# A hybrid MLA, mLSTM and expert trunk: router copies, places product, output weights and one z block are moved

## The edit

Four things. ScalarE makes all four copies of the transposed x in both routers (VectorE made the last), and loads its sigmoid table before the second tile's copies. The opening product of the second tile's second half is issued after the `places` products. The first parts of the attention output weights for the first half of the columns lie in the buffers of x and of the LayerNorm's scale and offset, those of the second half in the first 4096 words of the ring; so x and scales are loaded once the first half of the output product is done, and ring units 2 and 3 may be requested when the projections are done; the order of the first 16 units changes. In the mLSTM, z block 0 is issued inside the last rounds of the loop.

```diff
--- before.py
+++ after.py
@@ -130,10 +130,12 @@
 
         ring_at = aligned_base()
         ring = sb("ring", [P, RING * UNIT])
+        x_tok_at = aligned_base()
         x_tok = sb("x_tok", [P, TC, D])
         xT_at = aligned_base()
         xT = sb("xT", [P, DC, S])
         xT_r = rounded("xT_r", DC * S, xT_at)
+        ln_gb_at = aligned_base()
         ln_gb = sb("ln_gb", [P, 2, D])
         cols = sb("cols", [P, COLS])
         ident = sb("ident", [P, P])
@@ -331,7 +333,7 @@
 
         TURN_BANKS = ((4, 4), (4, 2), (4, 4))
 
-        XT_BY_ACT, XT_BY_DVE = (0, 3, 7), (0, 1, 5)
+        XT_BY_ACT, XT_BY_DVE = (0, 4, 8), (0, 0, 4)
         SCORES_BANK = ((7, 6), (2, 3))
         B_LOGITS_BANK = 4
         X_PARTS = 3
@@ -387,20 +389,19 @@
         C_SPLITS = 2 * (DC - WHOLE)
 
 
-        WO_PIECES = [slice(2 * q, 2 * q + 2) for q in range(HEADS - 1)] + [slice(2 * HEADS - 2, 2 * HEADS - 1),
-                                                                            slice(2 * HEADS - 1, 2 * HEADS)]
+        WO_PIECES = [slice(2 * q, 2 * q + 2) for q in range(HEADS)]
         wo_all = ring[:, W_O:W_O + HEADS * D]
         wo_lo = w_lo[:, W_O:W_O + HEADS * D]
-        wo_hi_last = rounded("wo_hi_last", 512, arena_at + 4 * A.sq_at)
-        assert (2 * HEADS - 1) * 512 <= W_UKV and A.sq_at >= A.pT_end
+        wo_hi_of = [rounded("wo_hi_in_x", TC * D, x_tok_at)[:, :], rounded("wo_hi_in_ln", 2 * D, ln_gb_at)[:, :],
+                    w_lo[:, 0:2 * D], w_lo[:, 2 * D:4 * D]]
+        assert 4 * D <= W_UQ
         A.oT_hi = xT_hi
         A.oT_lo = rounded("oT_lo", HEADS * S, arena_at + 4 * A.oT_at)[:, :].rearrange("p (k s) -> p k s", k=HEADS)
 
         def wo_hi(ps):
 
-            if ps.start == 2 * HEADS - 1:
-                return wo_hi_last[:, :]
-            return w_lo[:, ps.start * 512:ps.stop * 512]
+            n, at = divmod(ps.start, 4)
+            return wo_hi_of[n][:, at * 512:(at + ps.stop - ps.start) * 512]
 
 
         C_PARTS = ((slice(0, 256), 0), (slice(256, W_IN_COLS), 2))
@@ -454,8 +455,6 @@
             load(wuq, a["mla_uq"], "w_u_in")
             load(wukv, a["mla_ukv"], "w_u_in")
             load(wo, a["mla_o"], "w_o_in")
-            load(x_tok[:, :, :], a["x"].rearrange("(c p) d -> p c d", p=P), "x_in")
-            load(ln_gb[:, :, :], a["ln"][0].partition_broadcast(P), "ln_gb_in")
             for name, dst, src in (("small", router_w[:, :, :], a["router_w"]),
                                    ("small", router_b[:, :], a["router_b"].partition_broadcast(P)),
                                    ("small", A.wk_of_block, a["wk_of_block"]),
@@ -506,14 +505,18 @@
 
             def mla_region_free(u):
 
+                if u == 5:
+                    sp.wait_ge(sem("y_ready"), TC)
+                    load(x_tok[:, :, :], a["x"].rearrange("(c p) d -> p c d", p=P), "x_in")
+                    load(ln_gb[:, :, :], a["ln"][0].partition_broadcast(P), "ln_gb_in")
                 if u >= RING:
                     if u < RING + 2:
                         sp.wait_ge(sem("o_made"), HEADS)
                     return
                 begin, end = u * UNIT, (u + 1) * UNIT
-                if end > W_UKV and begin < W_O:
+                if end > W_UQ and begin < W_O:
                     sp.wait_ge(sem("proj_made"), len(PROJ))
-                if begin < W_UKV:
+                if begin < 4 * D:
                     sp.wait_ge(sem("y_ready"), 4)
                 if end > W_O and begin < W_O + HEADS * D:
                     sp.wait_ge(sem("y_ready"), 2 if end <= W_O + HEADS * D // 2 else 4)
@@ -521,7 +524,7 @@
                     sp.wait_ge(sem("gate_w_made"), 1)
 
 
-            extra = moe(0, mla_region_free, [10, 14, 15, 4, 12, 13, 11, 5, 6, 7, 0, 1, 2, 3, 8, 9])
+            extra = moe(0, mla_region_free, [10, 14, 15, 2, 3, 4, 12, 13, 5, 6, 11, 0, 1, 7, 8, 9])
 
             def mlstm_unit_used(u):
 
@@ -712,7 +715,7 @@
             def turned_x(n, t):
 
 
-                for j in range(2 if n == 1 else 2 - t):
+                for j in range(2):
                     act.wait_ge(sem("xT_made"), LN_STEPS * n + 2 * t + j + 1)
                     nc.scalar.copy((xT_hi if n == 1 else xT)[:, j * 4:j * 4 + 4, t * P:(t + 1) * P],
                                    bank[TURN_BANKS[n][t] + j][:, :].rearrange("p (k s) -> p k s", k=4)
@@ -809,6 +812,7 @@
                 nc.scalar.copy(E.x_hi[:, 0], x_tok[:, 0]).then_inc(sem("x_hi"), 1)
                 turned_x(2 * layer, 0)
                 rstd_root(2 * layer, 1)
+                own.did(nc.scalar.activation(act_stats[:, 5:6], eps[:, :], ACT.Sigmoid))
                 turned_x(2 * layer, 1)
                 for half in range(2):
                     hs = slice(half * 512, half * 512 + 512)
@@ -1023,16 +1027,9 @@
                 for t in range(TC):
                     for j in range(2):
                         at = (slice(None), slice(4 * j, 4 * j + 4), slice(t * P, (t + 1) * P))
-                        dve.wait_ge(sem("xT_by_act"), 3 + 2 * t + j + 1)
+                        dve.wait_ge(sem("xT_by_act"), XT_BY_ACT[1] + 2 * t + j + 1)
                         V.tensor_tensor(xT_lo[at], bank[TURN_BANKS[1][t] + j][:, :].rearrange("p (k s) -> p k s", k=4),
                                         xT_hi[at].bitcast(F32), ALU.subtract).then_inc(sem("xT_by_dve"), 1)
-
-            def turned_x(n):
-
-                dve.wait_ge(sem("xT_made"), LN_STEPS * (n + 1))
-                V.tensor_copy(xT[:, 4:, P:], bank[TURN_BANKS[n][1] + 1][:, :].rearrange("p (k s) -> p k s", k=4)
-                              ).then_inc(sem("xT_by_dve"), 1)
-
 
             for k in range(WHOLE, DC):
                 n = 2 * (k - WHOLE)
@@ -1169,7 +1166,6 @@
 
                     own.did(V.memset(E.full_rounds[:, r:r + 1], float(SLOTS * (r + 1)) if r < MAX_ROUNDS - 1 else FAR))
 
-                turned_x(2 * layer)
                 for half in range(2):
                     hs = slice(half * 512, half * 512 + 512)
                     dve.wait_ge(sem("x_hi"), layer * X_PARTS + 1 + half + 1)
@@ -1694,19 +1690,19 @@
                 turn_half(n, 1, 1, LN_NORM[n])
                 pe.wait_ge(sem("xT_by_act"), XT_BY_ACT[n] + 3)
                 logits(1, 0)
-                pe.wait_ge(sem("xT_by_dve"), XT_BY_DVE[n] + 1)
+                pe.wait_ge(sem("xT_by_act"), XT_BY_ACT[n] + 4)
                 logits(1, 1).then_inc(sem("scores"), 1)
                 pe.wait_ge(sem("ln_done"), n * LN_STEPS + 2 * TC)
                 start_sum(0, 1)
                 pe.wait_ge(sem("scores_by_act"), (layer + 1) * TC)
-                for half in range(2):
-                    start_sum(1, half)
+                start_sum(1, 0)
                 pe.wait_ge(sem("mask_ready"), layer + 1)
                 mm(bank[7][:, 0:16], before_bf[:, :], E.mask[:, 0], start=True, stop=True)
                 mm(bank[7][:, 16:32], before_bf[:, :], E.mask[:, 1], start=True, stop=False)
                 mm(bank[7][:, 16:32], ones_bf[:, :], E.mask[:, 0], start=False, stop=True)
                 mm(bank[7][:, 64:80], ones_bf[:, :], E.mask[:, 0], start=True, stop=False)
                 mm(bank[7][:, 64:80], ones_bf[:, :], E.mask[:, 1], start=False, stop=True).then_inc(sem("places"), 1)
+                start_sum(1, 1)
 
                 def gather(first_k, b):
 
@@ -1847,6 +1843,13 @@
             turn_x(1, 1)
             unread(8, bank[6])
 
+            def z(c):
+                if c < 2:
+                    pe.wait_ge(sem("xm_ready"), IC - 1 + c)
+                else:
+                    pe.wait_ge(sem("z_ready"), c - 1)
+                inner(IC + c, bank[c % 2]).then_inc(sem("inner_made"), 1)
+
             for i in range(IC + 3):
                 if i < IC:
                     if i >= 2:
@@ -1867,6 +1870,8 @@
                         last = mm(bank[4 + c % 2][:, t * V_COLS:(t + 1) * V_COLS], xm[:, t * P:(t + 1) * P],
                                   w3[:, P:], start=True, stop=True)
                     last.then_inc(sem("qkv_made"), 1)
+                if i == IC:
+                    z(0)
                 if i >= 3:
                     c = i - 3
                     pe.wait_ge(sem("qk_ready"), c + 1)
@@ -1883,14 +1888,7 @@
                        skip_group_check=True).then_inc(sem("scored"), 1)
 
 
-            def z(c):
-                if c < 2:
-                    pe.wait_ge(sem("xm_ready"), IC)
-                else:
-                    pe.wait_ge(sem("z_ready"), c - 1)
-                inner(IC + c, bank[c % 2]).then_inc(sem("inner_made"), 1)
-
-            for c in range(4):
+            for c in range(1, 4):
                 z(c)
 
             pe.wait_ge(sem("gate_rows"), 2)
```

## The computation

```python
for i in range(DEPTH):                      # DEPTH = 2
    if i % 2 == 0:
        y = mla_mixer(x, ...)               # ends in: return o @ w_o
    else:
        y = mlstm_mixer(x, ...)             # starts: xm, z = split(x @ w_in, 2); uses silu(z) at its end
    x = layer_norm(DN_ALPHA * x + y, ln_g[i, 0], ln_b[i, 0])
    y = grouped_moe(x, router_w, router_b, moe_w_gate[i], moe_w_up[i], moe_w_down[i])
    x = layer_norm(DN_ALPHA * x + y, ln_g[i, 1], ln_b[i, 1])

def grouped_moe(x, router_w, router_b, w_gate, w_up, w_down):
    scores = sigmoid(x @ router_w)
    sel = (scores + router_b).reshape(B, S, N_GROUPS, EXPERTS_PER_GROUP)
    # best group by the sum of its two best; its two best experts; gates normalized over them
    for e in range(N_EXPERTS):
        h = silu(x @ w_gate[e]) * (x @ w_up[e])
        y = y + gate[..., e:e + 1] * (h @ w_down[e])
```

## Baseline

| | |
|---|---|
| time, median of 3 runs | 760.92 us (759.41 to 763.11) |
| profiled execution: its own time, its span | 761.49 us, 759.8 us |
| TensorE busy | 726.5 us, 96% |
| VectorE busy | 333.0 us, 44% |
| ScalarE busy | 211.9 us, 28% |
| GpSimd busy | 60.0 us, 8% |
| mean DMA rate over the span | 324 GB/s, 246.00 MB |
| mean granted TensorE clock | 0.984 of full speed |

### Profiler output for the unedited kernel

How to read it: one execution, slowest core, us unless ns; L and a number is a source line. 1 busy time by engine, 2 the same in 40 slices (tenths; PEclk the granted TensorE clock), 3 DMA queues, 4 the chain that set the end, 5 groups by cost and what they waited for, 6 DMA issues and landing times.

```text
span 759.8 us, 10345 instructions
## 1 busy us (share of the span) xinstructions
PE 726.5 (96%) x3914; PEld 441.0 (58%) x3914; DVE 333.0 (44%) x679; ACT 211.9 (28%) x380; POOL 60.0 (8%) x117
## 2 busy tenths in 40 slices
PE   7889989999999999998999999999999999999994
PEld 6767864344434443488998997787444344434441
DVE  4776382121112111278885678897421122112115
ACT  4455131010111000265553665443110011101113
POOL 2020410000000000042221000001000000000000
PEclk9999999999999999999999999999899999999998
DMA  8960699999999999995321434049999999999993
GB/s 325 417 253 1 250 379 422 421 421 420 420 421 421 421 421 422 419 421 213 139 112 57 167 123 155 1 154 422 398 424 420 421 420 420 420 422 421 421 421 126
DMA packets 35599, 246.00 MB, mean 324 GB/s; under 512 B 4192, under 2 KB 5088, under 8 KB 7008
## 3 DMA queue, kind: packets, MB, share of 16 engines
q1 hardware_dynamic: 35552, 245.36, 79.1%
HBM read 244.30 MB, written 1.05 MB: 323 GB/s over the span
## 4 chain that ended last, share of the span: by engine, by line
PE 78%; DVE 8%; DMA 5%; SPq 3%; ACT 3%; issue 2%; POOL 1%; DVEq 0%; ACTq 0%
PE bank L1764 26%; PE bank L1795 13%; PE bank L1717 5%; PE bank L1733 4%; DMA arena<-in_moe 4%; PE bank L1825 3%; PE bank L1827 3%; PE bank L1826 3%; SPq L497 3%; PE bank L1570 2%; PE bank L1586 2%; PE bank L1964 2%; PE bank L1966 2%; PE bank L1965 2%; PE bank L1680 1%
## 5 line engine op out<-in xcount | busy, mean ns | idle before, releaser
L1290 DVE TENSOR_TENSOR arena<-arena,bank 128x512 f32<-128x512 f32 x16 | 11.0, 688 | 214.7 <-ACT arena L836 214.7
L1764 PE MATMUL bank<-ring,x_tok 128*64 128x512 f32 x448 | 98.1, 594 | 0.4 <-DMA ring<-in_moe 0.4
L1795 PE MATMUL bank<-ring,arena 128*64 128x512 f32 x384 | 85.7, 595 | 0.0
L836 ACT ACTIVATE arena<-bank 128x512 f32<-128x512 f32 x16 | 9.6, 598 | 222.4 <-PE bank L1764 222.4
L1827 PE MATMUL bank<-xT_r,w_lo 128*128 128x256 f32 x248 | 71.0, 286 | 0.0
L1764 PE MATMUL bank<-ring,xT 128*64 128x512 f32 x320 | 70.6, 593 | 0.0
L1764 PEld LDWEIGHTS bank<-ring,x_tok 128*64 128x64 f32 x448 | 31.4, 137 | 63.0 <-issue 58.8
L1795 PEld LDWEIGHTS bank<-ring,arena 128*64 128x64 f32 x384 | 26.5, 137 | 49.6 <-issue 48.0
L1825 PE MATMUL bank<-xT_r,w_hi 128*128 128x256 f32 x168 | 49.7, 296 | 0.0
L1764 PEld LDWEIGHTS bank<-ring,xT 128*64 128x64 f32 x320 | 22.9, 137 | 44.2 <-issue 43.5
L1826 PE MATMUL bank<-w_hi 128*128 128x256 f32 x168 | 48.2, 287 | 0.0
(11 more groups left out here) (339 smaller groups left out, 1296.4 us busy)
## 6 DMA issues: line engine op xcount, KB each, us to landing
ring<-in_moe SPq DMA_DIRECT2D x144, 1024.0 KB, 16.3
arena<-in_moe SPq DMA_DIRECT2D x46, 1024.0 KB, 17.2
ring<-in_mlstm SPq DMA_DIRECT2D x24, 1024.0 KB, 6.2
ring<-in_mla_o SPq DMA_DIRECT2D x1, 4096.0 KB, 24.9
ln_gb<-in_ln SPq DMA_DIRECT2D x4, 1024.0 KB, 29.1
ring<-in_mla_ukv SPq DMA_DIRECT2D x1, 2048.0 KB, 15.7
ln_gb<-in_moe SPq DMA_DIRECT2D x2, 1024.0 KB, 19.1
ring<-in_mla_in SPq DMA_DIRECT2D x3, 576.0 KB, 8.1
```

Of the source, the lines that this page charges most:

```text
L1764: last = mm(bank[4 + m][side[e], :], xg[:, k, side[e]], w[:, m, e], start=(k == 0), stop=(k == DC - 1), skip_group_check=True)
L1795: last = mm(bank[5 - half][side[e], :], E.hT[:, f, side[e]], w[:, ff, e], start=(f == 0), stop=(f == FC - 1), skip_group_check=True)
```

## Measured

New time over old: 0.9958, so close to no change.

The changed kernel takes 758.52 us (755.20 to 761.13, 20 runs), the one before 761.60 us in 20 runs beside it: a ratio of 0.9958, 95% interval 0.9946 to 0.9971, so 3.2 us faster. The forecast was 757.4 us, within 754.3 to 760.8. The total came out as forecast, but of its three terms one had the wrong sign and one was half of what it should have been.

The account below looks back on a forecast made before the run. In both expert stages TensorE and the weight stream run nearly level, so time is won only between them: 1.1 (first router) + 1.4 (mLSTM) + 1.0 (second router) = 3.5 us, giving 757.4 us. Range 754.3 to 760.8 us.

Parts of the forecast that it names:

- three terms: Gains forecast for the first router (1.1 us), the mLSTM (1.4 us) and the second router (1.0 us), 3.5 us in sum.
- 1.1 us from the first router: First router: about 2.0 us saved by earlier copy and moved product, less about 0.9 us for late x; net 1.1 us.
- 1.4 from the z block: mLSTM: TensorE idles 2.4 us in slices 400:440; the z block in the last loop should fill 1.4 us.
- 1.0 from the second router: Second router: same 2.0 us saving, but only the weight stream's dip, 1.1 us, can be won; counted as 1.0 us.
- let x land near 91 us: First router: x, requested near 85.5 us, lands near 91 and the scales near 93, costing the norm about 0.9 us.
- The saving in the routers: Both routers: earlier last copy and third opening product moved under the one-hots, together about 2.0 us in each.
- the opening product that goes behind the places: Routers: the third opening product runs under the 1.4 us in which VectorE makes one-hots, if the mask is ready.
- The earlier copy: Routers: ScalarE takes the last transposed quarter of x while VectorE still normalizes, about 0.7 us earlier.
- the early sigmoid table: Routers: loading the sigmoid table early helps the mask be ready in time; no separate size given.
- the weight stream would take back the second router's gain: Adverse case: x and scales 3 us later and the stream takes back both router gains, about 762 us; slower 0.10.

## Review

### Why the total was right and two of its terms were not

**The main cause: the z block.** One block of the mLSTM's z product, moved into the last rounds of its loop, makes the kernel 3 us faster. Put into the kernel before alone, it gives 757.49 us against 760.97 (ratio 0.9962); taken out of the changed kernel, it leaves 760.94 us against 761.48 of the kernel before (0.9994, 95% interval 0.9978 to 1.0010). So the block is worth 2.7 to 2.9 us, and all the rest of the change together comes to nothing that can be measured. In the profile the score product that waited 1.90 us for VectorE near 406 us waits no more.

**That the total fitted is luck.** Forecast were 1.1 us from the first router, 1.4 from the z block and 1.0 from the second router. Between the two profiles the end of the first experts came 1.65 us later, the stage with the mLSTM got 3.67 us shorter and the second router 1.25 us shorter. Two errors of 2.8 and 2.3 us stand against each other.

**The term for the z block was too small.** The prediction took 1.4 us of 2.4 us of idle. It was 1.9 us: half of the time at half clock (1.2 instead of 2.4 GHz) taken off, the mLSTM stage needs 190.9 to 191.1 us in five kernels with the block in the loop and 192.8 to 193.0 in three without. The other 0.8 to 1.0 us goes with the clock: the mean granted clock over the runs is 0.9836 with the block alone and 0.9822 before, and time multiplied by clock (an estimate of what the kernel needs at full clock) falls by 1.9 us only, from 747.4 to 745.5. Whether the closed gap keeps the clock up stays open: with the same gap filled by eight products that nobody reads, the clock was 0.9820 and the time 760.99 us, that of before.

**The first router was forecast 1.1 us faster and is slower, by the profiles.** The prediction let x land near 91 us and counted 0.9 us for it. That step held: x landed at 90.54, and the norm came 0.86 us later. The next step failed: the delay was priced as time on VectorE alone, and TensorE's clock stands nowhere in the sum. TensorE, which had finished its products as before, stood idle for 1.43 us instead of 0.80 ahead of the second tile's transposes; the half clock began at 101 us instead of 104 and lasted 10.2 us instead of 3.4. The last 16 records of the logits took 3.24 us. Three kernels bear on it. With the part on the output weights taken back (buffers, late loads, order of the units) the changed kernel took 756.20 us (ratio to the kernel before 0.9930), 2.1 us less than with it, and the half clock was 6.8 us. With the router changes taken back and the late loads kept (758.77 us) the 10.2 us stayed. With x late and six unread products in TensorE's wait, the half clock was 6.8 us, the gather began 2.5 us earlier, and the kernel took 755.57 us (0.9923). Against the changed kernel's 0.9958 (0.9946 to 0.9971) the last is clear (0.9902 to 0.9945), the first only nearly (0.9908 to 0.9951). Time multiplied by mean clock, an estimate as above, is 744.9 us with the part on the output weights and without it (clock 0.9821 and 0.9853), so by this estimate its price is half clock. The Trainium skill, "TensorE: Matmul & The Clock Gate", section "What's actually happening", says that the array's default is the half clock and that activity releases the full one again; the run with the filled wait agrees in that its clock fell 3 us later.

Not shown is that the longer wait sets the moment of the fall. With x early and a wait of 0.80 us the clock fell near 101.4 us all the same, and with the wait filled it fell near 104.4 us although TensorE was busy in every microsecond from 94 to 107. All three kernels with x late and the wait open had 10.2 us at half clock there, the five others at most 6.8; what makes these 6.8 us stays open. The late loads, the buffers and the order of the units were only taken back together.

The load itself: issued at 85.61 us on an idle stream, 1 MB landed after 4.93 us. The Trainium skill, "DMA: Bandwidth & Descriptors", section "Anatomy of one DMA — SWDGE (gpsimd) path", gives about 2 us and the bytes at 436 GB/s for a transfer that GpSimd issues. SyncE issued this load; carried over to it, that would be an estimate of 4.4 us. The trace is 0.5 us above it, and the trace decides.

One profile overstates the loss. From the last output product to the first gather the kernel before took 13.67 us, but two kernels with the very same code in that stage (the one before with the z block alone, and with unread products in its place) took 14.93 and 14.90, with 6.8 us at half clock instead of 3.4. Against these the changed kernel's 16.65 us are 1.7 us more, not 3.0.

**The saving in the routers was put at 2.0 us each; it is 0.4 us in the first and about 1.5 in the second.** In the second, four kernels with the router changes take 20.5 to 20.8 us from the third norm to the gather, four without them 22.1 to 22.3. So the 1.0 us counted for it came near by two errors, a saving put too high and a loss to the weight stream that did not come. The prediction added 1.4 us for the opening product that goes behind the places, "if the mask is ready by then". In the first router it was not ready in time. Of the kernel before, the mask on VectorE's timeline, and the places in the chain of waits:

```profile
107.44 0.19 DVE L1219 SCALAR_TENSOR_TENSOR arena<-arena 128x32 bf16<-128x32 f32 x1
```

```profile
108.22 0.01 PE bank L1705
```

VectorE finished the mask at 107.63 and the places began at 108.22, so 0.6 us was all that could be won. Nor were the 1.4 us the product's own cost: most of the three ran at half clock, while the first such product of this router took 1.02 us at full clock. The second router ran its three opening products at the lower clock, 5.31 us instead of the first router's 4.37, and they did end last by far:

```profile
531.50 5.31 PE bank L1680 x6
```

The changed kernel has there, with the third product behind the places:

```profile
533.10 0.20 DVE arena L1215
...
533.65 1.39 PE bank L1676 x2
535.04 4.06 PE bank L1713 x32
```

From the end of the logits to the gather it is 5.50 us instead of 6.81, and that is the whole gain of this router. The earlier copy, put at 0.7 us, gave nothing there: from the start of the third norm's last part (VectorE on the first tile's second half) to the end of the logits it is 13.28 us against 13.21 before, as TensorE, at half clock, has the logits to do in any case. Nor did the early sigmoid table give anything to speak of in the first router: before, the table was in place at 104.0 us, when the logits had only just ended at 103.86. By time, the router changes are worth 2.4 us without the part on the output weights (ratio 0.9930 with them, 0.9962 without) and 0.3 us with it (0.9958 against 0.9962), each ratio with an interval of 0.1 to 0.2% on either side; the profiles say 1.7 us. That is not settled closer.

**The stream.** The prediction feared that the weight stream would take back the second router's gain; it did not: behind the second router each pair of experts takes 25.7 to 25.8 us in both kernels, and TensorE waits for no weights before or after. It is the first experts that the stream limits. Before, TensorE waited for weights twice toward their end, 0.38 us at 306.56 and 0.52 us at 318.00; the chain of the kernel before there, a transfer ahead of the last products:

```profile
289.36 28.59 DMA arena<-in_moe
...
318.00 1.96 PE bank L1795 x8
```

In three kernels the gather began before 111 us: the one before (109.72), the changed one with the output weights taken back (110.59) and that with the filled wait (110.18). In them the last scaling of expert output began at 319.99, 319.94 and 320.09, 209.4 to 210.3 us after the gather. In the five whose gather began at 112.08 or later it came 208.9 to 209.0 us after it. So a gather earlier than the 109.72 of the kernel before would hardly have ended the first experts sooner: the 1.1 us forecast for the first router could not have come through, even had its sum been right. The stream also took half of the loss back: of the 3.0 us by which the changed kernel's gather was late, 1.65 were left at the end of the first experts. The change's own reordering did not lift this limit, as 320.09 us with it and 319.94 without it show. A likely reason, not tested: the two units requested earlier are balanced by 2 MB of x and scales that the stream now carries in the same stretch.

**What is left open.** Why the half clock near 350 us came in four of eight profiles and was absent in four, with a wait of 2.3 or 2.4 us ahead of it in each. The Trainium skill, "TensorE: Matmul & The Clock Gate", section "What's actually happening", says that the window in which activity is watched runs freely and doesn't reset when a kernel starts, so that the same kernel differs from run to run. The changed kernel's twenty runs agree: their mean clock goes from 0.977 to 0.989, and the time from 761.13 to 755.42 us at these two ends.

### What to carry to other kernels

Before a load is moved from an idle early stage to "just in time", look at who waits for its user: a delay of 0.9 us on a norm became 2.1 us from the last output product to the gather (16.65 us against 14.54), with 3.4 us more at half clock behind a longer wait of TensorE. Move real work into a wait; unread products paid in the first router, where the chain runs through TensorE (ratio from 0.9958 to 0.9923), and gave nothing in the mLSTM, where the clock fell elsewhere instead (1.0003). A product that is taken off a path saves only what lies between its end and the next thing that ends there, so read the end of the rival chain, here the mask, before the whole length is counted. And a saving ahead of a stage that waits for its weights at the end comes to nothing there.

### What the runs showed of the hardware that was not expected

The stretches at half clock come and go in one and the same code: 3.4 or 6.8 us in the first router of three kernels with the same instructions there, none or 3.4 us near 350 us. A comparison of two single profiles carried about 1.3 us of that in one stage. Half of the half-clock time taken off, the mLSTM stage agreed within 0.2 us among five kernels.

Six unread products of 0.27 us each raised the mean clock of the whole kernel from 0.9821 to 0.9875 over the runs, which is 8 us less at half clock by an estimate from these two means, though the wait that they fill is 1.4 us long.
